# First half of the latent projection's sums placed between the modulation chunks, and the bias table's fill split

## The diff under test

The last two modulation chunks are loaded after the two chunks of `win`. The first four steps `k` of seven of the ten units of `win` are summed, each in a bank of its own, between the products of modulation chunks three and four and their transposes; their last four steps and the other three units follow. All five token tiles are now transposed before the second modulation chunk. The bias table's two memsets are made at the start, one half by VectorE and one by GpSimd; GpSimd writes the table's values after the first unit of `win`; the store of the table is issued after the load of `ukv` instead of after that of `win`'s second chunk. The slots of the weights, the banks of the modulation and some semaphore counts follow from that.

```diff
--- before.py
+++ after.py
@@ -284,7 +284,7 @@
 
         def hcol(norm, tiles):
 
-            return upto(norm, tiles) + (3 if norm != "m0" else 0)
+            return upto(norm, tiles) + (6 if norm != "m0" else 0)
 
         def turned(norm, halves):
 
@@ -323,6 +323,10 @@
         ADA_QK = (2, 4, 6, 9, 11)
         WIN = ((0, 0), (1, 0), (0, 1), (1, 1), (2, 0), (2, 1), (3, 0), (3, 1), (4, 0), (4, 1))
         PV = 512 + 256
+
+        def win_bank(u):
+
+            return (4, 5, 0, 1, 2, 3, 6, 4, 5, 6)[u]
 
         def blocks_of(l, w):
 
@@ -356,12 +360,12 @@
 
 
         FRONT = (0, 2, 1, 3)
-        LOADS = [[("ada", 0, j) for j in FRONT] + [("win", 0, 0), ("win", 0, 1), ("uq", 0, 0), ("uq", 0, 1), ("ukv", 0, 0)]
+        LOADS = [[("ada", 0, FRONT[0]), ("ada", 0, FRONT[1]), ("win", 0, 0), ("win", 0, 1), ("ada", 0, FRONT[2]), ("ada", 0, FRONT[3]), ("uq", 0, 0), ("uq", 0, 1), ("ukv", 0, 0)]
                  + [("ada", 0, j) for j in range(4, 12)] + [("wo0", 0, 0), ("wo0", 0, 1)] + [("ada", 1, j) for j in range(4)],
                  [("ada", 1, 4), ("qkv", 0, 4), ("qkv", 0, 5), ("ada", 1, 5), ("ada", 1, 6), ("qkv", 0, 2), ("qkv", 0, 3), ("ada", 1, 7), ("ada", 1, 8),
                   ("qkv", 0, 0), ("ada", 1, 9), ("ada", 1, 10), ("qkv", 0, 1), ("ada", 1, 11), ("wo1", 0, 0), ("wo1", 0, 1)]]
 
-        SLOTS_ = [[0, 1, 2, 3, 0, 1, 2, 0, 2] + [0, 1] * 4 + [0, 1] + [2] * 4,
+        SLOTS_ = [[0, 1, 2, 0, 3, 1, 1, 0, 2] + [0, 1] * 4 + [0, 1] + [2] * 4,
                   [4, 1, 2, 0, 0, 1, 2, 0, 0, 1, 0, 0, 2, 0, 0, 2]]
 
         def in_columns(i):
@@ -378,7 +382,7 @@
 
         def ada_bank(i):
 
-            return 2 if 12 <= i < 16 else 7 if 4 <= i < 12 else 6 + i % 2
+            return 2 if 12 <= i < 16 else 7 if 1 <= i < 12 else 6 + i % 2
 
         def ada_out_at(i):
 
@@ -386,7 +390,7 @@
 
         def mod_at(i):
 
-            return 2 * 512 + P if i >= 12 else 4 * 512 + i % 2 * P
+            return 2 * 512 + P if i >= 12 else (4 if i < 2 else 7) * 512 + P + i % 2 * P
 
         def source(what, l, j):
             return a["ada"][l, j] if what == "ada" else a["ukv"] if what == "ukv" else a[what][j]
@@ -487,9 +491,9 @@
                     sp.dma_start(GU[0], a["gu"][0][EXPERT[0]]).then_inc(u_in[0], 16)
                     sp.wait_ge(a_o, NW)
                     sp.dma_start(GU[1], a["gu"][0][EXPERT[1]]).then_inc(u_in[1], 16)
-                if n == 5:
-
-                    sp.wait_ge(s_toep, 1)
+                if n == 8:
+
+                    sp.wait_ge(s_toep, 2)
                     sp.dma_start(toepD, toep.rearrange("h v r d a -> h (v r) (d a)")).then_inc(s_toepd, 16)
             def bias_in_head(h):
                 for v in range(3):
@@ -609,6 +613,7 @@
                 pool.dma_start(vecb[at + 16:at + 24, :], a["adab"][l, 2:4, 0, 512:].rearrange("j (g n) -> j g n", n=P)).then_inc(s_rows, 16)
             link(pool.memset(adab[:, :], 0.0))
             pool.dma_start(rpbs.rearrange("h d r -> h (d r)"), a["rpb"]).then_inc(s_rows, 16)
+            link(pool.memset(toep[:, 1], -NEG))
             link(pool.memset(zero, 0.0))
             def bias_in(i):
 
@@ -624,12 +629,6 @@
                 if i < 23:
                     bias_in(i + 1 if i != 11 else 16)
 
-            pool.wait_ge(s_rows, 80)
-            link(pool.memset(toep, -NEG))
-            for v, (d0, d1) in enumerate(((0, 31), (7, 23))):
-                for r in range(ROWS):
-                    ins = pool.tensor_scalar(toep[:, v, r, TOEP - 16 - d1:TOEP - 16 - d0, :], rpbr[:, 31 - d1:31 - d0, 7 - r:15 - r], -1.0, None, ALU.mult)
-            ins.then_inc(s_toep, 1)
             pool.dma_start(latG[:, 0:QL], bass.AP(a["qnorm"].tensor, 0, [[0, P], [1, QL]])).then_inc(s_par, 16)
             pool.dma_start(latG[:, QL:QL + KVL], bass.AP(a["kvnorm"].tensor, 0, [[0, P], [1, KVL]])).then_inc(s_par, 16)
             pool.dma_start(rbias, bass.AP(a["rbias"].tensor, 0, [[0, P], [1, E]])).then_inc(s_par, 16)
@@ -642,7 +641,12 @@
                     rows = slice(TOK + r * P, TOK + (r + 1) * P)
                     pool.dma_start(hD[l][rows, :], zero).then_inc(s_yz, 16)
                     pool.dma_start(xD[l][rows, :], zero).then_inc(s_yz, 16)
-
+            pool.wait_ge(s_rows, 80)
+            pool.wait_ge(s_toep, 1)
+            for v, (d0, d1) in enumerate(((0, 31), (7, 23))):
+                for r in range(ROWS):
+                    ins = pool.tensor_scalar(toep[:, v, r, TOEP - 16 - d1:TOEP - 16 - d0, :], rpbr[:, 31 - d1:31 - d0, 7 - r:15 - r], -1.0, None, ALU.mult)
+            ins.then_inc(s_toep, 1)
 
             pool.wait_ge(s_toepd, 16)
             pool.dma_start(krw[:, 4, :], a["krope"]).then_inc(s_ck, 16)
@@ -821,7 +825,9 @@
 
                 i = l * 12 + (FRONT.index(j) if l * 12 + j < 4 else j)
                 if i >= 2:
-                    pe.wait_ge(m_cp, i if 4 <= i <= 16 else i - 1)
+                    pe.wait_ge(m_cp, i if i <= 16 else i - 1)
+                if i == 3:
+                    pe.wait_ge(m_md, col_rank(i))
                 if 13 <= i < 16:
                     pe.wait_ge(m_md, col_rank(i))
                 slot = w_wait(pe, "ada", l, j)
@@ -976,6 +982,9 @@
                     pe.wait_ge(s_ck, 32)
                 else:
                     pe.wait_ge(l_n, 2 * t + 2)
+                if n < 2:
+                    pe.wait_ge(g_ea, AT_EA["win"] + n + 2)
+                    pe.wait_ge(g_ed, AT_ED["win"] + n + 2)
                 if n >= 2:
                     pe.wait_ge(l_ta, min(n - 1, 4))
                     pe.wait_ge(l_td, n - 1)
@@ -993,29 +1002,55 @@
             pe.transpose(bank(5, 16), vecs[0:16, :], const[0:16, C_ID:C_ID + 16]).then_inc(s_vt, 1)
             x_transposes("m0", 0)
             pe.wait_ge(s_cond, 1)
+            x_transposes("m0", 1)
             ada(0, FRONT[0])
-            x_transposes("m0", 1)
             pe.wait_ge(s_rows, 80)
             pe.transpose(bank(5, 48, 16), vecb[0:48, :], const[0:48, C_ID:C_ID + 48]).then_inc(s_vt, 1)
             mod_transpose(0)
             x_transposes("m0", 2)
             x_transposes("m0", 3)
+            x_transposes("m0", 4)
             ada(0, FRONT[1])
-            x_transposes("m0", 4)
             mod_transpose(1)
-            for p in (2, 3):
-                ada(0, FRONT[p])
-                mod_transpose(p)
-
-            w = [w_(w_wait(pe, "win", 0, j), KD, 336) for j in range(1)]
-            for u, (t, j) in enumerate(WIN):
-                if u == 2:
-                    w.append(w_(w_wait(pe, "win", 0, 1), KD, 336))
-                pe.wait_ge(n_ta, NT + (1, 1, 2, 2, 3)[t])
-                pe.wait_ge(n_td, NT + (1, 1, 2, 2, 3)[t])
-                gemm_unit("win", u, 336, KD, lambda k: hT[:, k, t * P:(t + 1) * P], lambda k: w[j][:, k, :])
-                if u in (4, 5, 7, 9):
-                    lat_transposes((4, 5, 7, 9).index(u))
+
+            win = [w_(w_slot("win", 0, j)[0], KD, 336) for j in range(2)]
+
+            def win_steps(u, ks):
+
+                t, j = WIN[u]
+                for half in (0, 1):
+                    if 4 * half in ks:
+                        pe.wait_ge(n_ta, NT + 3 * half + (1, 1, 2, 2, 3)[t])
+                        pe.wait_ge(n_td, NT + 3 * half + (1, 1, 2, 2, 3)[t])
+                for k in ks:
+                    ins = pe.matmul(bank(win_bank(u), 336), hT[:, k, t * P:(t + 1) * P], win[j][:, k, :], start=(k == 0), stop=(k == KD - 1))
+                if KD - 1 in ks:
+                    ins.then_inc(g_mm, 1)
+
+            lower, upper = range(KD // 2), range(KD // 2, KD)
+            w_wait(pe, "win", 0, 0)
+            for u in (0, 1, 4, 6):
+                win_steps(u, lower)
+            ada(0, FRONT[2])
+            w_wait(pe, "win", 0, 1)
+            win_steps(2, lower)
+            mod_transpose(2)
+            ada(0, FRONT[3])
+            win_steps(3, lower)
+            mod_transpose(3)
+            win_steps(5, lower)
+            for u in range(7):
+                win_steps(u, upper)
+            lat_transposes(0)
+            pe.wait_ge(g_ea, AT_EA["win"] + 1)
+            pe.wait_ge(g_ed, AT_ED["win"] + 1)
+            win_steps(7, range(KD))
+            lat_transposes(1)
+            win_steps(8, range(KD))
+            lat_transposes(2)
+            pe.wait_ge(g_ea, AT_EA["win"] + 4)
+            win_steps(9, range(KD))
+            lat_transposes(3)
             for j in range(2):
                 w = w_(w_wait(pe, "uq", 0, j), 3, 768)
                 for n in range(2):
@@ -1023,7 +1058,6 @@
                         u = (j * 2 + n) * NT + t
                         if u == 0:
                             pe.wait_ge(g_ea, AT_EA["win"] + 5)
-                        if u == 1:
                             pe.wait_ge(g_ed, AT_ED["win"] + 5)
                         if u <= 4:
                             pe.wait_ge(l_ta, t + 1)
@@ -1505,9 +1539,7 @@
                 for c0, c1 in ((0, 256), (256, 512), (512, 640)):
                     c = c0 // 512
```

(20 more changed lines are left out.)

## The computation

```python
def ada_modulation(cond, w, b):
    mod = jax.nn.silu(cond) @ w + b
    return [m[:, None, :] for m in jnp.split(mod, 6, axis=-1)]

def modulate(h, shift, scale):
    return h * (1.0 + scale) + shift

def mla_compress(h, w_in, q_norm, w_uq, kv_norm):
    B, S, _ = h.shape
    lat = h @ w_in                                   # 1024 -> 384 + 256 + 32
    c_q = lat[..., :MLA_Q_LORA]
    c_kv = lat[..., MLA_Q_LORA:MLA_Q_LORA + MLA_KV_LORA]
    k_rope = lat[..., MLA_Q_LORA + MLA_KV_LORA:]
    q = (rmsnorm(c_q, q_norm) @ w_uq).reshape(B, S, MLA_HEADS, MLA_NOPE_DIM + MLA_ROPE_DIM)
    return q, rmsnorm(c_kv, kv_norm), k_rope

    # layer 0
    hs = modulate(rmsnorm(xs, norm_mix[layer]), sh_a_s, sc_a_s)
    q_s, ckv_s, kr_s = mla_compress(hs, mla_w_in[j], mla_q_norm[j], mla_w_uq[j], mla_kv_norm[j])
    out_s = mla_attend(q_s,
                       jnp.concatenate([ckv_s, cache_mla_ckv[:, j]], axis=1),
                       jnp.concatenate([kr_s, cache_mla_krope[:, j]], axis=1),
                       mla_w_ukv[j], mla_w_o[j])
```

## The kernel as it stood

| | before |
|---|---|
| time, median of 3 runs | 1280.56 us (1279.06 to 1281.65) |
| time of the profiled execution | 1282.7 us |
| its span | 1280.9 us |
| TensorE busy | 1233.4 us (96%) |
| VectorE / ScalarE / GpSimd busy | 648.7 / 342.3 / 223.9 us |
| TensorE's share of the chain that ended last | 89% |

### Profiler output for the unedited kernel

How to read it: one execution, slowest core, us unless ns; L and a number is a source line. 1 busy time by engine, 2 the same in 40 slices (tenths; PEclk the granted TensorE clock), 3 DMA queues, 4 the chain that set the end, 5 groups by cost and what they waited for, 6 DMA issues and landing times.

```text
span 1280.9 us, 19420 instructions
## 1 busy us (share of the span) xinstructions
PE 1233.4 (96%) x7501; PEld 709.7 (55%) x7501; DVE 648.7 (51%) x1546; ACT 342.3 (27%) x801; POOL 223.9 (17%) x305
## 2 busy tenths in 40 slices
PE   5899999999999999999999999999999999999995
PEld 4565466766745654444444455555885465444442
DVE  4222266666645565444465335432884566544446
ACT  4121245544522300000032000003883330000003
POOL 6310510010110012222130101032221001222220
PEclk8899999999999999999999999999999999999998
DMA  9711331122475469999981274533325437999966
GB/s 379 273 38 70 138 127 68 67 93 109 198 271 195 144 234 377 379 378 377 361 271 63 74 264 167 197 112 106 88 62 215 187 115 282 373 376 380 377 204 207
DMA packets 45866, 268.92 MB, mean 210 GB/s; under 512 B 7076, under 2 KB 13620, under 8 KB 31936
## 3 DMA queue, kind: packets, MB, share of 16 engines
q1 hardware_dynamic: 22672, 192.85, 38.4%
q0 software_dynamic: 17344, 53.87, 14.7%
q10 hardware_dynamic: 5760, 20.97, 4.3%
HBM read 230.23 MB, written 35.86 MB: 208 GB/s over the span
## 4 chain that ended last, share of the span: by engine, by line
PE 89%; DVE 4%; DMA 3%; issue 2%; ACT 1%; POOL 0%; POOLq 0%; SPq 0%; ACTq 0%; DVEq 0%
PE PS L1227 16%; PE PS L968 13%; PE PS L1184 11%; PE PS L1335 11%; PE PS L1244 8%; PE PS L811 5%; PE PS L1097 5%; PE PS L817 4%; PE PS L1139 3%; PE PS L1393 2%; PE PS L833 2%; PE PS L1049 2%; PE PS L1356 2%; PE PS L1100 1%; PE PS L947 1%
## 5 line engine op out<-in xcount | busy, mean ns | idle before, releaser
L1184 PE MATMUL PS<-weights,ht 128*128 128x512 f32 x320 | 146.0, 601 | 0.0
L1335 PE MATMUL PS<-ht,weights 128*128 128x128 f32 (+1 forms) x512 | 140.2, 435 | 0.6 <-DMA weights<-in_qkv 0.6
L968 PE MATMUL PS<-weights,ht 128*128 128x336 f32 (+1 forms) x320 | 117.6, 526 | 2.0 <-ACT ht L1508 1.6
L1227 PE MATMUL PS<-big 128*128 128x512 f32 x256 | 113.1, 593 | 0.9 <-ACT big L1630 0.9
L1335 PEld LDWEIGHTS PS<-ht,weights 128*128 128x128 f32 x512 | 77.8, 191 | 63.2 <-issue 62.3
L1636 ACT ACTIVATE big<-PS 128x256 f32<-128x256 f32 x34 | 13.1, 385 | 333.8 <-PE PS L1227 333.8
L811 PEld LDWEIGHTS PS<-const,big 128*128 128x128 f32 (+1 forms) x547 | 66.7, 142 | 46.3 <-issue 36.8
L1184 PEld LDWEIGHTS PS<-weights,ht 128*128 128x128 f32 x320 | 57.8, 190 | 61.0 <-issue 60.9
L968 PEld LDWEIGHTS PS<-weights,ht 128*128 128x128 f32 x320 | 61.0, 193 | 53.6 <-issue 40.1
L811 PE MATMUL PS<-const,big 128*128 128x128 f32 (+1 forms) x547 | 79.2, 280 | 6.6 <-DVE big L1816 4.2
L1227 PE MATMUL PS<-weights,big 128*128 128x512 f32 x192 | 84.4, 592 | 0.0
(11 more groups left out here) (271 smaller groups left out, 1849.9 us busy)
## 6 DMA issues: line engine op xcount, KB each, us to landing
weights<-in_ada SPq DMA_DIRECT2D x22, 2048.0 KB, 8.9
big<-in_gu SPq DMA_DIRECT2D x16, 2048.0 KB, 20.0
weights<-in_gu SPq DMA_DIRECT2D x12, 2048.0 KB
rows<-in_down SPq DMA_DIRECT2D x18, 1024.0 KB, 11.7
weights<-in_down SPq DMA_DIRECT2D x16, 1024.0 KB, 20.2
ht<-in_gu SPq DMA_DIRECT2D x6, 2048.0 KB
weights<-in_qkv SPq DMA_DIRECT2D x6, 2048.0 KB, 8.5
weights<-in_wo SPq DMA_DIRECT2D x4, 2048.0 KB, 7.8
```

The costliest lines, as they stand in the source:

```text
L968: ins = pe.matmul(bank(4 + u % 2, n), lhs(k), rhs(k), start=(k == 0), stop=(k == ks - 1))
L1184: ins = pe.matmul(bank(4 + j), OT[:, k, t * P:(t + 1) * P], w[j][:, k, :], start=(k == 0), stop=(k == KD - 1))
L1227: ins = pe.matmul(bank(0), gatT[:, k, :], w[:, k, :], start=(k == 0), stop=(k == KD - 1))
L1335: ins = pe.matmul(bank(bb, n1 - n0), w[:, k, m * P:(m + 1) * P], hT[:, k, n0:n1], start=(k == 0), stop=(k == KD - 1))
```

## Measured

New time over old: 1.0078, so slower.

| | before | changed |
|---|---|---|
| time, median | 1280.51 us (6 runs, 1279.06 to 1281.65) | 1290.89 us (6 runs, 1288.82 to 1292.92) |
| ratio | | 1.0078, 95% interval 1.0064 to 1.0092 |
| span of the profiled execution | 1280.9 us | 1291.1 us |
| TensorE busy | 1233.4 us | 1235.0 us |

The change costs 0.78%, 8.2 to 11.8 us. TensorE's busy time is the same within 2 us, so the loss is mostly time in which it stands still.

What follows compares the result with a forecast made beforehand. The prediction took the front as bound by TensorE's own instruction order. An 11 us stall less 4.5 us gain, plus about half a microsecond for the clock, took 1280.56 us to 1287.5 us, range 1282.5 to 1292.

Steps and rivals of the forecast that it cites:

- The wait: At the fifth pair of latent transposes: the cached rotary key lands 15 us after the query projection begins, stalling TensorE 11 us.
- counted as 13 us: Bias table's store, queued behind the second query-weight chunk and key-value weights: at most 14.1 us, taken as 13.
- The clock behind the wait: After the idle time, TensorE's clock rising again costs about half a microsecond more.
- The gain in front: Between 19 and 40 us, reordered sums and the early memset fill part of TensorE's idle time, winning 4.5 us.
- the bound: TensorE's idle time between 19 and 40 us: the front can win no more than about 7.4 us.
- The sum: Whole kernel: 11 us stall less 4.5 us gain, plus about half a microsecond for the clock, makes 7 us slower.
- The rival: Store doesn't queue, lands in 8.2 us; stall about 6.5, front wins 7.4, kernel 1279.5 us; chances: faster 0.08, same 0.07.

## Afterwards

### Why the prediction was right

The forecast was 1287.5 us, range 1282.5 to 1292, slower with a chance of 0.85; the kernel took 1290.89 us against 1280.51, a ratio of 1.0078 (1.0064 to 1.0092). It was worked out as a wait of 11 us, less 4.5 us won in front, and half a microsecond for the clock.

**The main cause.** TensorE waits 9.76 us, in order and with nothing to fill the time, for the cached rotary key at the fifth pair of latent transposes. The key lies on the bias table's place, so it may be loaded only when the table is stored, and the change issues the store behind the second query-weight chunk, whose slot is free only when the last projection unit is done: at 82.19 us, though the table was full at 67.85. With only the store issued ahead of that chunk the changed kernel took 1279.27 us, 0.25% less than the kernel before (0.15 to 0.36%). That one line is worth 1.03% (1.0078 over 0.9975), 13.2 us (some 11 to 15 by the two intervals), and turns a loss into a gain. With the store one place later, just behind that chunk, the kernel took 1291.13 us, so it is mainly the wait for that chunk's slot that counts. Loading the same key later in the kernel before, with nothing else changed, made TensorE wait 3.92 us and cost 4.6 us (1.8 to 7.6).

**The wait: right in mechanism, 11 us forecast, 9.76 measured.** The forecast let the key land 15 us after the query projection begins; it was 13.9 (82.11 to 95.98 us). The store was counted as 13 us, by the bytes ahead of it in its queue and its own. It took 11.5, but for another reason than bytes alone: without anything ahead it takes 6.4 us, behind the query chunk 7.6. Moving the store ahead of the key-value weights only, which had been counted as 7.8 us of the queue, left 8.17 us of the wait, since the key's load then shares the DMA engines with those weights and takes 4.8 us instead of 2.0; the kernel stayed at 1291.13 us.

**The clock behind the wait: mis-sized, half a microsecond forecast, 2.4 measured.** After 9.76 us without work the granted clock was 0.50 from 96.0 to 100.3 us, and TensorE took 5.10 us from the end of the wait to the query projection's long run of 66 matmul instructions, instead of 2.70 before. This is the term that was missed most. The price did not grow with the wait: it was 2.69 us behind the wait of 8.17 us (store just behind the second query chunk) and 2.68 behind that of 3.92 (key late in the kernel before). From the begin of the query projection to that run the changed kernel lost 12.4 us, close to the 13.2 that the moved line is worth.

**The gain in front: 4.5 us forecast, about 3.2 measured.** The profiled execution showed 7.15, near the whole 7.4 us of idle time that the forecast had set as the bound. But the same 32 instructions of the first-half sums took 9.28 us in that execution and 12.18 in one of the kernel with the moved store, with a clock of 0.91 and 0.66 from 20 to 40 us. In the three executions with the new order the query projection began at 82.11, 84.92 and 86.85 us, and in three with the old (one of them with the early memsets) at 89.26, 86.84 and 87.59: 3.3 us apart in the mean, and not apart one by one. The 7.15 was in good part luck; the 3.2 comes from the times of the kernel with the moved store. The forecast also called the front bound by TensorE's own order and left the DMA engines out, which were busy all the time from 20 to 40 us (share 1.01 before, 1.00 changed). It gave part of the gain to the early memset, which frees VectorE's token scaling (5.57 us for one instruction before, 0.75 with it); alone in the kernel before, the memset changed nothing (ratio 1.0004, 0.9992 to 1.0017), and TensorE then waited 1.81, 1.23 and 2.17 us for weights. The sums and the new order of loads are needed for any of it.

**The sum.** -3.2 us in front and +12.4 us for wait and clock make +9.2, inside the measured 8.2 to 11.8 and 2.2 above the forecast's 7: the wait came 1.2 us shorter than forecast, the gain 1.3 smaller and the clock 1.9 dearer, so the errors cancelled in part. In the profiled pair the terms were -7.15, +12.4 and +4.4 where layer two begins, where a gather landed late and the clock fell again. Such a loss (4.4 and 4.0 us) was in the two profiled executions with the long waits, not in the one with the short wait, and not in the kernel before or the one with the store moved ahead of the chunk. But the kernel before with the early memsets, which has no wait, lost 1.6 us there behind a late gather as well. Whether the wait has a part in it stays open; the sum doesn't need it.

**The rival** was that the store would not queue and the kernel end at 1279.5 us. The store does queue (11.5 us from issue to landing behind the weights, 6.4 with nothing ahead), but what mattered more was when it was issued.

### What to carry to other kernels

When a transfer is moved in an engine's program, look not only for who reads its data but for who waits for its place: here the reader of the table comes late, and the next tenant of its SBUF was the urgent one. An issue put behind a load whose slot frees late inherits that wait, whatever its own data were ready for. And a gain in a stretch where TensorE's clock rises and falls is to be read from many runs, not from one profiled execution.

### What the runs showed of the hardware

- The same instructions at the same place ran 9.28, 10.97 and 12.18 us in three executions, at a granted clock of 1.00, 0.84 and 0.76: a spread of 2.9 us, nearly as large as the gain that was measured.
- Behind waits of 3.92, 8.17 and 9.76 us the low clock cost 2.68, 2.69 and 2.40 us: about the same, however long the wait.
- A store of 504 KB out of 16 partitions takes 6.4 us with nothing ahead of it, while 1152 KB of weights land in about 5. Its own time is not that of its bytes: from 72.6 to 79.3 us the DMA engines were busy for 0.74 of the time and moved 81 GB/s, against 419 GB/s at a share of 1.00 from 20 to 40 us of the changed kernel.
- A 16 KB load on another queue takes 2.0 us alone and 4.8 beside a 2048 KB load.
- One VectorE instruction (128x1024, float32) took 5.57 us while GpSimd filled 16x8064 elements of the table with a memset of 6.81 us, and 0.75 us where that memset came earlier.
